# Token-wise first norm, reordered setup loads and filler products at the start of a two-block transformer kernel

**Profile.** How to read it: one execution, slowest core, us unless ns; L and a number is a source line. 1 busy time by engine, 2 the same in 40 slices (tenths; PEclk the granted TensorE clock), 3 DMA queues, 4 the chain that set the end, 5 groups by cost and what they waited for, 6 DMA issues and landing times.

```text
span 1994.1 us, 35178 instructions
## 1 busy us (share of the span) xinstructions
PE 1940.5 (97%) x14503; PEld 1576.1 (79%) x14503; DVE 1041.4 (52%) x1509; ACT 798.0 (40%) x1217; POOL 173.5 (9%) x191
## 2 busy tenths in 40 slices
PE   6999999999999999999999999999999999999999
PEld 5777778888887687787778788888868887888887
DVE  6788765555324755778845534432265465343312
ACT  4345243333224545777634332322245353223222
POOL 1100000000014000000001111111100001111010
PEclk8999999999999999999999999999999999999999
DMA  9545223333323132000012233333222223333331
GB/s 320 180 137 148 85 74 95 95 97 114 107 84 82 57 97 84 11 12 8 8 58 75 85 101 98 95 116 101 58 74 80 88 82 89 95 96 106 108 102 43
DMA packets 313904, 181.60 MB, mean 91 GB/s; under 512 B 18717, under 2 KB 306611, under 8 KB 313780
## 3 DMA queue, kind: packets, MB, share of 16 engines
q1 hardware_dynamic: 308354, 162.82, 27.4%
q0 software_dynamic: 4608, 16.78, 2.7%
q10 hardware_dynamic: 818, 0.21, 0.0%
HBM read 177.69 MB, written 2.10 MB: 90 GB/s over the span
## 4 chain that ended last, share of the span: by engine, by line
PE 86%; DVE 6%; ACT 4%; issue 3%; ACTq 1%; POOL 0%; DVEq 0%; POOLq 0%
PE bank L261 23%; PE bank L263 23%; PE bank L262 23%; PE bank L2409 4%; DVE wlo L246 1%; PE bank L1333 1%; PE bank L1335 1%; PE bank L612 1%; PE bank L1334 1%; PE bank L2939 1%; PE bank L3046 1%; ACT whi L239 0%; ACTq L807 0%; PE bank L2944 0%; PE bank L2963 0%
## 5 line engine op out<-in xcount | busy, mean ns | idle before, releaser
L246 DVE TENSOR_TENSOR wlo<-raw,whi 128x1024 fp32r<-128x1024 f32 (+1 forms) x251 | 327.4, 1304 | 644.4 <-ACT whi L239 644.4
L239 ACT ACTIVATE whi<-raw 128x1024 fp32r<-128x1024 f32 (+1 forms) x251 | 280.6, 1119 | 636.6 <-PE bank L263 630.1
L261 PE MATMUL bank<-fh_hi,whi 128*128 128x512 f32 x991 | 387.6, 391 | 5.0 <-DVE wlo L246 3.5
L262 PE MATMUL bank<-fh_lo,whi 128*128 128x512 f32 x991 | 386.3, 390 | 0.0
L263 PE MATMUL bank<-fh_hi,wlo 128*128 128x512 f32 x991 | 386.1, 390 | 0.0
L261 PEld LDWEIGHTS bank<-fh_hi,whi 128*128 128x128 f32 x991 | 186.3, 188 | 46.0 <-DVE wlo L246 4.6
L263 PEld LDWEIGHTS bank<-fh_hi,wlo 128*128 128x128 f32 x991 | 186.4, 188 | 39.1
L262 PEld LDWEIGHTS bank<-fh_lo,whi 128*128 128x128 f32 x991 | 186.4, 188 | 39.1 <-issue 0.5
L261 PE MATMUL bank<-f_hi,whi 128*128 128x512 f32 x528 | 205.7, 390 | 0.0
L263 PE MATMUL bank<-f_hi,wlo 128*128 128x512 f32 x528 | 205.4, 389 | 0.0
L262 PE MATMUL bank<-f_lo,whi 128*128 128x512 f32 x528 | 205.4, 389 | 0.0
(11 more groups left out here) (522 smaller groups left out, 3172.5 us busy)
## 6 DMA issues: line engine op xcount, KB each, us to landing
raw<-in_w_up_dram SPq DMA_DIRECT2D x44, 512.0 KB, 3.7
raw<-in_ffn_w_gate_dram SPq DMA_DIRECT2D x44, 512.0 KB, 3.7
raw<-in_ffn_w_up_dram SPq DMA_DIRECT2D x44, 512.0 KB, 3.7
raw<-in_ffn_w_down_dram SPq DMA_DIRECT2D x32, 704.0 KB, 4.0
late<-in_ada_w_dram POOLq DMA_DIRECT2D x32, 512.0 KB, 4.1
raw<-in_rwkv_w_rkv_dram SPq DMA_DIRECT2D x24, 512.0 KB, 3.4
raw<-in_w_down_dram SPq DMA_DIRECT2D x16, 704.0 KB, 4.0
early<-in_ada_w_dram SPq DMA_DIRECT2D x16, 512.0 KB, 14.0
```

Of the source, the lines that this page charges most:

```text
L239: act.activation(halves_of(at)[0][:, 0:kts * P], raw_unit(at, kts), ACT.Copy).then_inc(hi_ready, 1)
L246: dve.tensor_tensor(lo[:, 0:kts * P], raw_unit(at, kts), hi[:, 0:kts * P].bitcast(F32), ALU.subtract)\
L261: pe.matmul(dst, hi, rhs_hi(k), start=first and k == 0, stop=False)
L262: pe.matmul(dst, hi, rhs_lo(k), start=False, stop=False)
```

**Timings so far.**

- median of three runs: 1996.53 us (1996.15 to 1998.69)
- profiled execution: its own time / span: 1995.88 us / 1994.1 us
- granted TensorE clock, mean over the span: 0.993 of full speed
- busy: PE / DVE / ACT: 97% / 52% / 40%
- share of the chain that ended last: PE / DVE / ACT: 86% / 6% / 4%
- busy in 40 to 50 us: PE / DVE: 7.14 / 8.40 us

**Task.**

```python
c_act = jax.nn.silu(c)                       # c: 1 x 1024
mod = c_act @ ada_w[l] + ada_b[l]            # ada_w: 1024 x 6144
sh1, sc1, g1, sh2, sc2, g2 = split(mod, 6)
h = rms_norm(x, norm1_g[l]) * (1.0 + sc1) + sh1   # mean of squares over the 1024 features of a token
proj = h @ w_in[l] + b_in[l]                 # w_in: 1024 x 2304
...
```

**Patch.**

- The sums of squares of the first norm are taken per token: ScalarE squares the token-major `x_tok` (four activations of 128 x 1024 that accumulate along the row), takes the root of four columns, VectorE takes the reciprocal of 128 x 4, and TensorE spreads it into PSUM by four products with the identity. The eight ones-products, and the squares between the copies of `x`, are gone.
- Tile 14 of `ada_w` goes through TensorE too (four tiles there, twelve on VectorE).
- The first two units of `w_in` are loaded behind tile 11, ahead of tiles 12 to 15, and their splits on VectorE stand ahead of its last two tiles.
- The modulation sums of feature tiles 0 and 1 lie in a PSUM bank of their own, and are added and turned into a gain on their own; tiles 2 to 7 follow inside the split, ahead of its tile 2.
- The first two units start on `h_hi` of tile 0 before its `h_lo` is there (`hi_there`).
- Filler products (`keep_busy`, 128 x 480 on constant data): four after the spread of the rope angles, three after tile 14, three after the last sums.

```diff
--- before.py
+++ after.py
@@ -523,7 +523,7 @@
             self.hi, self.lo, self.free = dst_hi, dst_lo, free
             self.t0, self.hi0, self.h0 = (c.claim(n) for c in (tmp_ready, nhi_ready, h_ready))
 
-        def dve(self, dve):
+        def dve(self, dve, ahead_of=()):
             def lower(k):
                 dve.wait_ge(nhi_ready.sem, self.hi0 + k + 1)
                 if self.shift is None:
@@ -536,6 +536,9 @@
 
             self.free(dve)
             for k in range(self.n):
+                for k_, work in ahead_of:
+                    if k_ == k:
+                        work(dve)
                 wait(dve, h_ready.sem, self.h0 + k - 2)
                 dve.scalar_tensor_tensor(tmp[:, (self.t0 + k) % 3, :], self.src(k), self.gains(k),
                                          self.rstd, ALU.mult, ALU.mult).then_inc(tmp_ready.sem, 1)
@@ -651,6 +654,36 @@
             dve.reciprocal(tok_rstd, tok_std).then_inc(rstd_ready.sem, 1)
             dve.wait_ge(spread_done.sem, self.spread0 + 1)
 
+
+    class FirstNorm(Norm):
+
+
+        def __init__(self):
+            self.sq0 = sq_ready.claim(NT)
+            self.std0, self.rstd0, self.spread0 = std_ready.claim(1), rstd_ready.claim(1), spread_done.claim(1)
+            self.sums, self.rstd = eps_col[:, 28:28 + NT], bank[NORM_BANK][:, :]
+
+        def act_square(self, act, t):
+            act.activation((whi, wlo)[t % 2][:, t // 2, 0:D], x_tok[:, t, :], ACT.Square,
+                           accum_out=self.sums[:, t:t + 1]).then_inc(sq_ready.sem, 1)
+
+        def act_root(self, act):
+            act.wait_ge(sq_ready.sem, self.sq0 + NT)
+            act.activation(tok_std, self.sums, ACT.Sqrt, bias=eps_col[:, 0:1], scale=1.0 / D).then_inc(std_ready.sem, 1)
+
+        def dve_reciprocal(self, dve):
+            dve.wait_ge(std_ready.sem, self.std0 + 1)
+            dve.reciprocal(tok_rstd, tok_std).then_inc(rstd_ready.sem, 1)
+
+        def pe_spread(self, pe):
+            pe.wait_ge(rstd_ready.sem, self.rstd0 + 1)
+            for t in range(NT):
+                mm = pe.matmul(bank[NORM_BANK][:, t * P:(t + 1) * P], tok_rstd[:, t:t + 1].to_broadcast([P, P]),
+                               ident[:, :], start=True, stop=True)
+            mm.then_inc(spread_done.sem, 1)
+
+        def dve_rstd(self, dve):
+            dve.wait_ge(spread_done.sem, self.spread0 + 1)
 
     w_in, w_o, ada_w = (A[n].rearrange("a k n -> (a k) n") for n in ("w_in", "w_o", "ada_w"))
     N_IN, N_O = 18, KD
@@ -687,7 +720,8 @@
         more = (at.c // RAW + 1) - (len(seq) + RAW - 1 - at.raw_slot) // RAW
         return slot_count[at.raw_slot] + more * 16 + at.i * (at.step // RAW * 16)
 
-    ON_PE = (2, 5, KD + 1)
+    ON_PE = (2, 5, KD + 1, 2 * KD - 2)
+    AHEAD_OF_UNITS = 12
     BY_DVE = [m for m in range(EARLY) if m not in ON_PE]
 
     def ada_used(m):
@@ -706,9 +740,12 @@
         x_in = A["x"].rearrange("b (t p) d -> (b t) p d", p=P)
         for t in range(NT):
             sp.dma_start(x_tok[:, t, :], x_in[t]).then_inc(x_landed, 16)
-        for m in range(EARLY):
+        for m in range(AHEAD_OF_UNITS):
             sp.dma_start(early[:, m, :], ada_rows(m)).then_inc(early_landed[m], 16)
         for kind, n, at in seq:
+            if at is seq[2][2]:
+                for m in range(AHEAD_OF_UNITS, EARLY):
+                    sp.dma_start(early[:, m, :], ada_rows(m)).then_inc(early_landed[m], 16)
             freed = None
             if at.c >= RAW:
                 freed = (lo_ready, seq[at.c - RAW][2].count)
@@ -861,10 +898,6 @@
             for t in range(NT):
                 tr = pe.transpose(bank[k % 2][:, t * P:(t + 1) * P], x_tok[:, t, k * P:(k + 1) * P], ident[:, :])
             tr.then_inc(x_turned, 1)
-            if k >= 2:
-                norm1.pe_sum_of(pe, k - 2)
-        for k in range(KD - 2, KD):
-            norm1.pe_sum_of(pe, k)
         pe.wait_ge(vec_landed, 16 * len(VEC_PLAN))
         for b in range(VB):
             m = P if b < VB - 1 else LAST_ROWS
@@ -872,12 +905,13 @@
         tr.then_inc(small_turned, 1)
 
     def act_setup(act):
+        act.wait_ge(const_ready, MORE_CONSTS)
+        act.wait_ge(x_landed, 16 * NT)
+        for t in range(NT):
+            norm1.act_square(act, t)
         for k in range(KD):
             act.wait_ge(x_turned, k + 1)
             act.activation(x[:, k, :], bank[k % 2][:, :], ACT.Copy).then_inc(x_ready.sem, 1)
-            if k:
-                norm1.act_square(act, k - 1)
-        norm1.act_square(act, KD - 1)
         act.wait_ge(small_turned, VEC_TURNED)
         act.activation(vecs[:, 0:n_vec], bank[5][:, 0:n_vec], ACT.Copy).then_inc(vecs_ready, 1)
 
@@ -938,7 +972,7 @@
 
     ada_evac, gain_ready = sem("ada_evac"), count("gain_ready")
     ada_sum = sem("ada_sum")
-    ADA_BATCH = [(0, 2), (2, 4), (4, 6)]
+    EARLY_SPLIT, EARLY_BANKS = 2, (7, 1)
 
     def ada_accumulate(dve, m):
 
@@ -946,7 +980,7 @@
         rows_ = late[:, m % RAW, :]
         acc, c_ = ada_acc[:, part % 2, :], cact[:, k:k + 1]
         if k == 0:
-            dve.wait_ge(ada_sum, part - 1)
+            dve.wait_ge(ada_sum, part if part > 2 else 1)
         dve.wait_ge(late_landed[m % RAW], ((m - EARLY) // RAW + 1) * 16)
         if k:
             dve.wait_ge(*ada_used(m - 1))
@@ -970,24 +1004,29 @@
             ins = dve.tensor_scalar(acc, early[:, m, :], c_, None, ALU.mult)
         ins.then_inc(ada_done, 1)
 
+    def early_column(part, n):
+
+        return bank[EARLY_BANKS[n >= EARLY_SPLIT]][:, part * KD + n:part * KD + n + 1]
+
     def pe_early(pe, m):
 
         part, k = divmod(m, KD)
         if m == ON_PE[0]:
             pe.wait_ge(cact_ready, CACT)
+            pe.wait_ge(x_ready.sem, KD)
         pe.wait_ge(early_landed[m], 16)
         for n in range(KD):
-            pe.matmul(bank[ADA_BANKS[0]][:, part * KD + n:part * KD + n + 1], early[:, m, n * P:(n + 1) * P],
-                      cact[:, k:k + 1], start=m == ON_PE[0] and n == 0, stop=False)
+            pe.matmul(early_column(part, n), early[:, m, n * P:(n + 1) * P], cact[:, k:k + 1],
+                      start=m == ON_PE[0] and n in (0, EARLY_SPLIT), stop=False)
 
     def pe_early_sums(pe, part):
 
         pe.wait_ge(ada_done, len([m for m in BY_DVE if m // KD <= part]))
         for n in range(KD):
-            mm = pe.matmul(bank[ADA_BANKS[0]][:, part * KD + n:part * KD + n + 1],
-                           ada_acc[:, part, n * P:(n + 1) * P], ones[:, 0:1], start=False,
-                           stop=part == 1 and n == KD - 1)
-        mm.then_inc(ada_sum, 1)
+            mm = pe.matmul(early_column(part, n), ada_acc[:, part, n * P:(n + 1) * P], ones[:, 0:1], start=False,
+                           stop=part == 1 and n in (EARLY_SPLIT - 1, KD - 1))
+            if n == KD - 1 or part == 1 and n == EARLY_SPLIT - 1:
+                mm.then_inc(ada_sum, 1)
 
     ADA_SPAN = 32
 
@@ -996,7 +1035,7 @@
         pe.wait_ge(*ada_used((part + 1) * KD - 1))
         batch = part // 2
         if batch == 2:
-            pe.wait_ge(ada_evac, 2)
+            pe.wait_ge(ada_evac, 3)
         for n in range(KD):
             m = part % 2 * KD + n
             cols = slice(m * ADA_SPAN, min(m * ADA_SPAN + SPAN, T))
@@ -1004,16 +1043,28 @@
                            ones[:, 0:cols.stop - cols.start], start=True, stop=True)
         mm.then_inc(ada_sum, 1)
 
+    def early_mod(dve, second):
+        dve.wait_ge(ada_sum, 2 + second)
+        if not second:
+            dve.wait_ge(vecs_ready, 1)
+        ks = slice(EARLY_SPLIT, KD) if second else slice(0, EARLY_SPLIT)
+        both = lambda t_: t_.rearrange("p (a k) -> p a k", a=2)[:, :, ks]
+        dve.tensor_tensor(both(mod[:, 0:2 * KD]), both(bank[EARLY_BANKS[second]][:, 0:2 * KD]),
+                          both(vecs[:, col["ada_b"]:col["ada_b"] + 2 * KD]), ALU.add).then_inc(ada_evac, 1)
+        dve.wait_ge(ada_evac, 1 + second)
+        dve.scalar_tensor_tensor(gain[:, ks], mod[:, KD:2 * KD][:, ks], 1.0, vecs[:, col["norm1"]:col["norm1"] + KD][:, ks],
+                                 ALU.add, ALU.mult).then_inc(gain_ready.sem, 1)
+        dve.wait_ge(gain_ready.sem, GAIN0 + 1 + second)
+
+    GAIN0 = gain_ready.claim(2)
+
     def ada_add(dve, batch):
-        a, b = ADA_BATCH[batch]
-        dve.wait_ge(ada_sum, b)
-        if batch == 0:
-            dve.wait_ge(vecs_ready, 1)
-        ab, a, b = col["ada_b"], a * KD, b * KD
-        sums = bank[ADA_BANKS[batch]][:, a:b] if batch == 0 else bank[ADA_BANKS[batch]][:, ::ADA_SPAN]
-        dve.tensor_tensor(mod[:, a:b], sums, vecs[:, ab + a:ab + b], ALU.add)\
+        a, b = 2 * batch * KD, 2 * (batch + 1) * KD
+        dve.wait_ge(ada_sum, 2 * batch + 3)
+        ab = col["ada_b"]
+        dve.tensor_tensor(mod[:, a:b], bank[ADA_BANKS[batch]][:, ::ADA_SPAN], vecs[:, ab + a:ab + b], ALU.add)\
            .then_inc(ada_evac, 1)
-        dve.wait_ge(ada_evac, batch + 1)
+        dve.wait_ge(ada_evac, batch + 2)
 
     def scaled_gain(dve, name, scale):
 
```

(32 more changed lines are left out.)

**Outcome.** The kernel needs nearly the same time, 0.23% more.

| | before | after |
|---|---|---|
| median, timed together on one chip (14 runs each) | 1995.87 us | 1999.95 us |
| ratio, 95% interval | | 1.0023 [1.0015, 1.0030] |
| profiled execution: its own time / span | 1995.88 / 1994.1 us | 1999.22 / 1997.4 us |
| first rotation (the product behind the first two units) | 58.78 us | 62.06 us |

A forecast was written before the change was run, and what follows sets the result against it. TensorE's queue was taken to bound the start: -1.9 and -2.6 us against +0.5, +3.4 (or +1.8) and +3.0 (or +1.5), so +2.4 at half clock or -0.7; about +0.5 taken, 1997.0 us, range 1991.5 to 2002.5.

The forecast's parts named there:

- What bounds the start: Setup: TensorE's queue, gapless from 28.46 us to the last sums ending at 42.87 us; VectorE's shorter work is off the path.
- The earlier start: Copies of x without squares and ones-products end at 26 us; tile 2 starts near 26.5 instead of 28.46: -1.9 us.
- The first columns: Last sums: the first two feature tiles need only 4 of 16 sum products, 0.88 of 3.52 us: -2.6 us.
- What is added: TensorE's queue: token norm spread +0.5; tile 14 +3.4 or +1.8; seven fillers ahead of the sums +3.0 or +1.5 us.
- The middle between the two clocks: Setup sum: +2.4 us at half clock, -0.7 where fillers bring the clock back; about +0.5 taken, 1997.0 us.
- The rows: Profile windows of the kernel before: granted clock 1.00 up to 32 us and 0.50 at 34 to 36 us.
- The half-clock sum: Setup terms added up with TensorE at half clock: +2.4 us.
- The strongest way to slower: Without ones-products the clock falls before tiles 2 and 5, 3.41 us each; sums stretch about 0.9 us: 2003 us; slower 0.22.

The follow-up runs named there:

- the cut change: Changed kernel cut behind the first six projection units, residual then stored, against the kernel before cut the same way: 103.18 us against 97.71 us.
- first and second timing: The unaltered changed kernel timed twice beside the kernel before: 1.0023 [1.0015, 1.0030], then 1.0024 [1.0014, 1.0033].

**Why the prediction was right on the parts and wrong on their balance.**

The forecast was no change, 1997.0 us (+0.5), with a range of 1991.5 to 2002.5. The kernel became slower by 0.23% [0.15%, 0.30%], from 1995.87 to 1999.95 us: inside the range of 11 us, but the sum was too low by 3.6 us, and that the time stayed inside is due to the width of the range.

**The main cause: TensorE is at half clock for longer.** In the setup of the profiled executions the clock was at 0.50 for 17.1 us before (32.8 to 49.9 us) and for 23.9 us after (29.6 to 53.5 us). Half of the 6.8 us more, an estimate of what half speed cost, is 3.4 us, and the loss in these executions is 3.3 us. (The estimate is low, because before the change TensorE stood idle for 2.9 us of its stretch, ahead of the first product.) With all behind the sixth projection unit cut off, the kernel became 5.4 us longer and its stretch at half clock 10.2 us longer (17.1 to 27.3 us), which is 5.1 us by the same estimate. So at equal clock the new queue would be hardly longer than the old one, if at all.

The change takes work off TensorE's front and puts more on its queue ahead of the first product, most of it at half clock. By the chains of waits, the two profiled executions:

| TensorE's queue | before, us | after, us | difference |
|---|---|---|---|
| start of tiles 2 and 5 | 28.46 | 25.34 | -3.1 |
| tiles 2 and 5, to the next piece | 3.66 | 3.71 | 0.0 |
| spread of the token norm | | 1.27 | +1.3 |
| sums of the first eight tiles | 2.63 | 3.20 | +0.6 |
| tile 9, spread of the angles | 4.59 | 4.60 | 0.0 |
| four fillers | | 1.90 | +1.9 |
| tile 14 | | 3.21 | +3.2 |
| three fillers | | 1.40 | +1.4 |
| start of the last sums | 39.35 | 44.63 | +5.3 |
| from there to the first product | 6.37 | 4.42 | -1.9 |
| first product | 45.72 | 49.05 | +3.3 |

The first rotation is 3.28 us later (58.78 to 62.06) and the span 3.3 us longer (1994.1 to 1997.4). With the ten fillers taken out of the cut change it is some 3 us longer than before. So the fillers are 2.0 to 2.4 us of it, half of the 4.7 us that they took at half clock, because without them the stretch at half clock was as long (27.3 us); the rest of the change is a net loss of some 3 us.

**The same over all timed runs of the whole kernel.** Each run has a span and a mean granted clock; span x (1 - clock) is an estimate, from these two, of what half clock cost it. The clock is given to 0.001, so one run is good to 1 us; the means hold within 0.3 to 0.8 us.

| whole kernel | runs | span x (1 - clock), us | rest of the span, us |
|---|---|---|---|
| before, beside the variants | 53 | 12.9 | 1983.0 |
| the change, first and second timing | 14 and 10 | 16.0 and 16.6 | 1982.6 and 1983.6 |
| the change without its fillers | 11 | 16.0 | 1980.8 |
| the change with tile 14 back on VectorE | 11 | 12.3 | 1983.7 |
| the change with the old loads | 11 | 15.8 | 1984.0 |
| the same without fillers | 11 | 15.1 | 1981.2 |
| the same with other fillers, between the transpositions of `x` | 11 | 17.6 | 1982.3 |

By this estimate the change lost 3 to 4 us more to the clock than the kernel before, and less than 1 us elsewhere. The change without its fillers and the change with tile 14 back on VectorE both took the time of before (1.0002 [0.9993, 1.0011] and 0.9997 [0.9988, 1.0006]), in two ways: without fillers the clock cost as much as in the change, and the rest was 2.2 us shorter; with tile 14 back on VectorE the clock cost no more than before, and the rest was no shorter. So the loss of clock goes with tile 14 as one-column products on TensorE, and the fillers neither save clock nor cost it in these means: they are work in the queue.

**What bounds the start: right.** The forecast named TensorE's queue as the limit and VectorE's shorter work as off the path. With the loads and splits put back in their old order VectorE had summed its last tile 7.5 us earlier than in the change, and the kernel still took 1.0020 of the time before, as the change itself.

**The earlier start: right, undersized.** The first products of `ada_w` tiles were to start 1.9 us earlier and start 3.1 us earlier: the copies of `x`, no longer interleaved with squares, ended near 25.2 us, not 26. What the forecast did not count: the fall of the clock came forward with them, by 3.2 us.

**The first columns: right, and not the whole path.** The sums of the first two feature tiles alone were to release the modulation. Their columns take 0.74 us from the start of the sums (44.63) to the modulation add (45.37), forecast 0.88. But the forecast let the time follow the first modulation columns, which came 2.5 us later, and left out what stands behind them in the same queue: the other columns and three more fillers, to 49.05 us. The first tile of `h_hi` was there by 47.3 us and had to wait for them.

**What is added: right at half clock, but for the spread.** Tile 14 at 3.4 us measured 3.2, the seven fillers ahead of the sums at 3.0 measured 3.3; the spread of the token norm at 0.5 measured 1.3, of which part ran at half clock.

**The middle between the two clocks: this step failed.** The forecast had +2.4 us if the clock stayed at half and -0.7 if the fillers brought it back, and took +0.5, a little under their middle of +0.85. The fillers did not bring it back: the granted clock was 0.50 from 29.6 us to 53.5 us, through all ten of them. The rows had shown half clock at 34 to 36 us under this kind of work, and nothing in them showed a few products of 0.43 us lifting it. The half-clock sum alone, +2.4 us, is short of the measured +3.3 us of the profiles and +4.1 us of the medians. It took the fall of the clock to stay where it was, so that the spread and the first eight tiles' sums came out 0.8 and 0.6 us too low, and it left out the queue behind the first columns.

**The strongest way to slower: it exists in part.** It had the clock fall before tiles 2 and 5 of `ada_w`, to give 2003 us. In the profile of the change it fell just after them (3.70 us together). In other executions it fell within them: 5.92 us in the cut change, 5.47 us in the kernel without fillers. How often that happens in the whole change no run shows; 2003 us were among its slowest runs, not its median. The reason given, that the ones-products are gone, is not borne out: with fillers put between the transpositions in their place the clock fell at 28.8 us all the same, 2.8 us after these products began.

**What stays open.** Single profiles do not show where these two kernels win their time: without fillers, and with tile 14 back on VectorE, the first rotation came 3.7 and 4.2 us later than in the profile of before, with the clock at half for 27.3 and 23.9 us of the setup. Behind the first rotation those executions were 1.8 to 1.9 us shorter than the profile of before, which was taken at another time. In two profiles of the change itself that part took 1935.3 and 1939.5 us, the longer one with the clock at half for part of the recurrent stage at 870 us. A kernel with the old loads and with its fillers between the transpositions of `x` instead had the first rotation at 61.22 us, the earliest of the variants, and took 1.0021; by the table it lost the most to the clock. So the later stages' clock moves the whole time by as much as the setup does. What decides where it falls there, whether the variants differ in it beyond chance, and how tile 14 on TensorE brings the loss of clock about, was not settled.

**What to carry to other kernels.**

Filler products are work in a queue. Here ten of them, 4.7 us at half clock, did not lift the clock, and the first product came 4.3 us earlier without them in the cut kernel; of that 2.0 to 2.4 us were left in the time. Take work off an engine and count, at the slow rate, what the same change puts back ahead of the point that others wait for, and behind it too; ask also whether the slow stretch itself grows longer, which here was the whole loss. Where profiles of single runs contradict the times, the spans and mean clocks of all runs can tell time lost to the clock from work added. A few microseconds in a 2 ms kernel are best timed with the kernel cut behind the stage in question: the runs of the whole change scattered by 6.7 us, those of the cut kernels by 1 to 2.6 us.

**What the runs showed of the hardware.**

In all eleven profiles the granted clock of TensorE fell from 1.00 to 0.50 (2.4 to 1.2 GHz) during the products of one column of tiles 2 and 5 or just behind them, 1.1 to 4.6 us after the first of them, whatever came ahead: at 32.8 us where products with ones had run up to 28 us, at 28.8 us where fillers had run between the transpositions. It was back 1.9 to 8.5 us after the first product of 512 columns on `h_hi`. Ahead of the fall the engine was busy without a gap (2.00 of 2 us in the row of 30 to 32 us of the kernel before).

The moment varies between executions: in the change the clock fell at 29.6 and 29.4 us in two whole executions and at 27.1 us in the cut one, 4.3, 4.2 and 1.1 us after the start of tiles 2 and 5, with the first rotation at 62.1, 61.9 and 65.0 us. The Trainium skill, page "TensorE: Matmul & The Clock Gate", section "Part 1: The HAM clock gate", says of the rise from half to full clock that its point varies by about 500 ns from run to run, because the monitor runs freely and does not start with the kernel. What these traces show is the fall, and it varied by more; what sets its moment no run here shows.

The granted-clock column reads 1.00 from the start of the span, but the first work ran at about half the later speed. In TensorE's timeline of before, four transpositions of one kind early on and later:

```profile
15.32 1.12 PE L862 MATMUL bank<-ident,x_tok 128*128 128x128 f32 x4 [3.36 <-ACT x L877]
...
19.98 0.60 PE L862 MATMUL bank<-ident,x_tok 128*128 128x128 f32 x4
```

They are 1.12 us and then 0.60 us long under the same reading of 1.00. In the change, after an idle stretch of TensorE from 12.3 to 19.8 us, the same transpositions became short only near 23 us. Ahead of its first change the column is better checked against the duration of a known instruction.
